# Expert rows added to the residual rows in HBM by an accumulating scatter

### Which function is being tuned?

```python
x = x + ga1 * _merge_heads(attn, conv_y, gate_b, g_attn_out, g_conv_out, w_out)
h = _rms_norm(x, g_norm2) * (1.0 + sc2) + sh2
x = x + ga2 * _hier_moe(h, w_rg, b_rg, w_re, b_re, w_eg, w_eu, w_ed)   # two experts' rows per token
...
y_prompt = _rms_norm(xp, g_final) * (1.0 + scp) + shp
y_sample = _rms_norm(xs, g_final) * (1.0 + scs) + shs
```

### What does the change do?

expert_rows_scratch (four half rows for each token) gives way to sum_rows_scratch (two for each token). ScalarE's queue stores the residual rows of the prompt there after each tile of h2, and SyncE's queue stores zeros in the rows of the samples early in the kernel. The scatters write with an add in the DMA, at the same row numbers as the gathers, and each waits until the one before has landed, since two experts may add to one row. The first waits for the residual rows and zeros. The last stage loads one row of 1024 for each token, already summed, in place of two, and the eight adds of the prompt tiles and one of the samples fall away. The sample rows are treated first.

```diff
--- before.py
+++ after.py
@@ -63,7 +63,7 @@
         q_rows_dram = nc.dram_tensor("q_rows_scratch", [B, HW], F32, kind="Internal").ap()
         h2_dram = nc.dram_tensor("h2_scratch", [2 * (T + B), D // 2], F32, kind="Internal").ap()
         rows_dram = nc.dram_tensor("sample_rows_scratch", [4, B, D], F32, kind="Internal").ap()
-        y_dram = nc.dram_tensor("expert_rows_scratch", [4 * (T + B), D // 2], F32, kind="Internal").ap()
+        sum_dram = nc.dram_tensor("sum_rows_scratch", [2 * (T + B), D // 2], F32, kind="Internal").ap()
 
 
 
@@ -215,7 +215,7 @@
         lg = view(R_h, 3524, [5, NG + NE])
 
         slot_is = view(R_t, 2048, [2, 5, P])
-        vals = view(R_sc, 2048, [2, 5, 3 * NE])
+        vals = view(R_sc, 2048, [2, 5, 2 * NE])
         oh = view(R_sc, 3008, [2, 5, NE])
         both = view(R_sc, 3328, [5, NE])
         both_sum = view(R_t, 3392, [5, NE])
@@ -239,7 +239,6 @@
         weights = view(R_m, 320, [NE])
         g_idx = view(R_m, 32, [NE]).bitcast(I32)
         mark = view(R_m, 96, [1])
-        s_idx = view(R_m, 64, [NE]).bitcast(I32)
 
         exp_w = [tuple(view(r, lo, [2048]) for lo in (0, 2048, 4096)) for r in (R_q, R_kv, R_w, R_cm)] \
             + [(view(R_sc, 0, [2048]), view(R_kv, 6144, [2048]), view(R_kv, 8192, [2048]))]
@@ -901,7 +900,7 @@
                 for t in range(a, b):
                     for c in range(2):
                         m = P if t < NT else B
-                        last = nc.tensor.matmul(bank[2][:, 0:3 * NE], slot_is[0:m, c, t, :], vals[0:m, c, t, :],
+                        last = nc.tensor.matmul(bank[2][:, 0:2 * NE], slot_is[0:m, c, t, :], vals[0:m, c, t, :],
                                                 start=(c == 0 and t == 0), stop=(c == 1 and t == NT))
                 return last
 
@@ -1320,6 +1319,9 @@
                 act.wait_ge(S["h2_ready"], i + 1)
                 act.dma_start(h2_dram[t * 2 * P:t * 2 * P + 2 * n, :].rearrange("(p a) d -> p (a d)", a=2),
                               h_row[i % 2][0:n, :]).then_inc(h2_out[i % 2], 16)
+                if t < NT:
+                    act.dma_start(sum_dram[t * 2 * P:(t + 1) * 2 * P, :].rearrange("(p a) d -> p (a d)", a=2),
+                                  x_r[:, t, :]).then_inc(S["vec_loaded"], 16)
 
             def rows_turned(i):
                 n = P if LATE[i] < NT else B
@@ -1420,12 +1422,11 @@
 
 
             act.wait_ge(S["y_all"], 1)
-            for b in range(B):
-                mine = y_dram[4 * (T + b):4 * (T + b + 1), :].rearrange("(a h) (s c) -> (h s) a c", a=2, c=P)
-                act.dma_start(y_s[B * b:B * (b + 1), :, :], mine).then_inc(yg_loaded[4], 16)
+            act.dma_start(y_s[:, 0, :], sum_dram[2 * T:2 * (T + B), :].rearrange("r (s c) -> (r s) c", c=P))\
+                .then_inc(yg_loaded[4], 16)
             for t in range(NT):
-                act.wait_ge(S["x1_ready"], t + 6)
-                step(nc.scalar.activation(junk2[:, :], x_r[:, t, :], ACT.Square, accum_out=ssq[:, t:t + 1]))
+                act.wait_ge(yg_loaded[t], 32)
+                step(nc.scalar.activation(junk2[:, :], y_g[t][:, 0, :], ACT.Square, accum_out=ssq[:, t:t + 1]))
                 nc.scalar.activation(ssq[:, t:t + 1], ssq[:, t:t + 1], ACT.Sqrt, bias=eps[:, 0:1], scale=1.0 / D)\
                     .then_inc(S["norm_sqrt"], 1)
                 if t == 2:
@@ -1862,9 +1863,7 @@
 
                 for c in range(2):
                     step(V.tensor_tensor(one(7 + c, a, b), one(4 + c, a, b), one(6, a, b), ALU.mult))
-                    step(V.tensor_scalar(one(9, a, b), tok2[:, a:b], 2.0, 2.0 * c - FAR, ALU.mult, ALU.add))
-                    for k, v in ((1, 9), (2, 7 + c)):
-                        V.tensor_tensor(vals[:, c, a:b, k * NE:(k + 1) * NE], oh[:, c, a:b, :], wide(v, a, b, NE), ALU.mult)
+                    V.tensor_tensor(vals[:, c, a:b, NE:2 * NE], oh[:, c, a:b, :], wide(7 + c, a, b, NE), ALU.mult)
                     step(V.tensor_tensor(vals[:, c, a:b, 0:NE], oh[:, c, a:b, :], wide(10, a, b, NE), ALU.mult))
 
             def ranks(a, b, done):
@@ -1889,9 +1888,8 @@
 
             def read_tables(done):
                 V.tensor_scalar(g_idx[:, :], bank[2][:, 0:NE], far_half[:, 0:1], None, ALU.add)
-                V.tensor_scalar(s_idx[:, :], bank[2][:, NE:2 * NE], far_half[:, 0:1], None, ALU.add)
                 rows = bank[2][:, 0:NE]
-                V.tensor_copy(weights[:, :], bank[2][:, 2 * NE:3 * NE]).then_inc(S["half_ready"], 1)
+                V.tensor_copy(weights[:, :], bank[2][:, NE:2 * NE]).then_inc(S["half_ready"], 1)
                 dve.wait_ge(S["half_ready"], done + 1)
                 V.scalar_tensor_tensor(tabs_s[:, :], rows, 2.0 * T - FAR, weights[:, :], ALU.is_ge, ALU.mult)
                 return V.scalar_tensor_tensor(tabs[:, :], rows, 2.0 * T - FAR, weights[:, :], ALU.is_lt, ALU.mult)
@@ -2031,25 +2029,18 @@
             dve.wait_ge(S["mod_spread"], 14)
             dve.wait_ge(S["mod_scaled"], 6)
 
-            def last_residual(t):
-                y = y_g[t][:, 0, :]
-                dve.wait_ge(yg_loaded[t], 32)
-                step(V.tensor_tensor(x_r[:, t, :], x_r[:, t, :], y, ALU.add))
-                V.tensor_tensor(x_r[:, t, :], x_r[:, t, :], y_g[t][:, 1, :], ALU.add).then_inc(S["x1_ready"], 1)
-
             def last_norm(t):
                 dve.wait_ge(S["norm_sqrt"], t + 6)
                 step(V.reciprocal(rstd[:, t:t + 1], ssq[:, t:t + 1]))
                 y = y_g[t][:, 1, :]
-                step(V.scalar_tensor_tensor(y, x_r[:, t, :], rstd[:, t:t + 1], scf_p[:, :], ALU.mult, ALU.mult))
+                step(V.scalar_tensor_tensor(y, y_g[t][:, 0, :], rstd[:, t:t + 1], scf_p[:, :], ALU.mult, ALU.mult))
                 V.tensor_tensor(y, y, shf_p[:, :], ALU.add).then_inc(S["fin_ready"], 1)
 
             def sample_residual():
 
                 x, ga = rows_s[:, 0, :], rows_s[:, 1, :]
                 dve.wait_ge(S["x_loaded"], 48)
-                dve.wait_ge(yg_loaded[4], 16 * B)
-                step(V.tensor_tensor(y_s[:, 0, :], y_s[:, 0, :], y_s[:, 1, :], ALU.add))
+                dve.wait_ge(yg_loaded[4], 16)
                 step(V.tensor_tensor(y_s[:, 0, :], y_s[:, 0, :], ga, ALU.mult))
                 step(V.tensor_tensor(x, x, y_s[:, 0, :], ALU.add))
                 step(V.tensor_tensor(sq_s[:, :], x, x, ALU.mult))
@@ -2061,13 +2052,9 @@
                 step(V.scalar_tensor_tensor(y_s[:, 1, :], rows_s[:, 0, :], rstd_s[:, 0:1], rows_s[:, 3, :], ALU.mult, ALU.mult))
                 V.tensor_tensor(y_s[:, 1, :], y_s[:, 1, :], rows_s[:, 2, :], ALU.add).then_inc(S["h_row_ready"], 1)
 
-            last_residual(0)
-            last_residual(1)
+            sample_residual()
             last_norm(0)
-            sample_residual()
-            last_residual(2)
             last_norm(1)
-            last_residual(3)
             last_norm(2)
             sample_norm()
             last_norm(3)
@@ -2191,13 +2178,12 @@
                                                bounds_check=2 * (T + B) - 1, oob_is_err=False)
 
             def scatter(s, col):
-                return pool.indirect_dma_start(y_dram, bass.IndirectOffsetOnAxis(col, 0), y_e[s][:, :], None,
-                                               bounds_check=4 * (T + B) - 1, oob_is_err=False)
+                return pool.indirect_dma_start(sum_dram, bass.IndirectOffsetOnAxis(col, 0), y_e[s][:, :], None,
+                                               bounds_check=2 * (T + B) - 1, oob_is_err=False, compute_op=ALU.add)
 
             def columns(e):
 
-                G.tensor_copy(e_cols[:, 0:1], g_idx[:, bass.ds(e, 1)])
-                return G.tensor_copy(e_cols[:, 1:2], s_idx[:, bass.ds(e, 1)])
+                return G.tensor_copy(e_cols[:, 0:1], g_idx[:, bass.ds(e, 1)])
 
             def hold(steps_done):
 
@@ -2215,7 +2201,11 @@
                     gather(e % 4, g_idx[:, e:e + 1]).then_inc(xe_loaded[e % 4], 16)
                 if e >= 4:
                     pool.wait_ge(S["y_ready"], e - 4 + 3)
-                    scatter(e % 4, s_idx[:, e - 4:e - 3]).then_inc(y_stored[e % 4], 16)
+                    if e == 4:
+                        pool.wait_ge(S["vec_loaded"], 16 * (6 + NT + 2))
+                    else:
+                        pool.wait_ge(y_stored[(e - 1) % 4], 16 * ((e - 5) // 4 + 1))
+                    scatter(e % 4, g_idx[:, e - 4:e - 3]).then_inc(y_stored[e % 4], 16)
             count = pool.value_load(max_count[0:1, 0:1], min_val=0, max_val=2 * (T + B))
             with pool.If(count > cap):
                 pool.sem_inc(S["ov_held"], 1)
@@ -2229,7 +2219,7 @@
                         gather(0, e_cols[:, 0:1]).then_inc(xe_loaded[0], 16)
                         pool.wait_ge(S["y_ready"], n + 3)
                         hold(3 * (n - NE) + 3)
-                        scatter(0, e_cols[:, 1:2]).then_inc(y_stored[0], 16)
+                        scatter(0, e_cols[:, 0:1]).then_inc(y_stored[0], 16)
```

(8 more changed lines are left out.)

### What does the profiler show before the change?

The page is one execution under the profiler, slowest core; times in us unless marked ns, Lnnn a source line. Parts: engine busy times, 40 slices in busy tenths (PEclk is TensorE's granted clock), DMA queues, the critical chain, the costliest instruction groups (busy, mean ns, idle before and its releaser), DMA issues.

```text
span 898.3 us, 9756 instructions
## 1 busy us (share of the span) xinstructions
PE 764.2 (85%) x3872; PEld 361.6 (40%) x3872; DVE 532.6 (59%) x659; ACT 171.3 (19%) x359; POOL 260.4 (29%) x271
## 2 busy tenths in 40 slices
PE   4979999789999999998997897858999888879720
PEld 1623333234444443334432434335555555545400
DVE  3196896878489997598799812561333222222238
ACT  3200211021131233132301210322111111111002
POOL 2462124334244342222355400002232212212100
PEclk9889999999999995585599798658999999999975
DMA  8999599998988999999989937655999999999733
GB/s 347 396 409 406 208 352 362 416 417 339 369 306 293 385 376 419 386 399 419 370 307 416 421 122 302 258 214 196 410 408 410 411 409 411 410 410 406 282 151 155
DMA packets 67140, 311.80 MB, mean 347 GB/s; under 512 B 12195, under 2 KB 12687, under 8 KB 42006
## 3 DMA queue, kind: packets, MB, share of 16 engines
q1 hardware_dynamic: 39994, 161.11, 45.6%
q0 software_dynamic: 24496, 145.65, 41.1%
q10 hardware_dynamic: 2604, 4.40, 1.3%
HBM read 304.42 MB, written 14.98 MB: 356 GB/s over the span
## 4 chain that ended last, share of the span: by engine, by line
PE 42%; DMA 25%; DVE 22%; issue 5%; SPq 3%; ACT 2%; POOL 1%; ACTq 0%; POOLq 0%; DVEq 0%
PE bank L556 8%; DVE R_kv L1512 6%; PE bank L974 6%; DMA R_kv<-in_w_expert_up_dram 5%; DVE R_sc L1514 5%; PE bank L521 4%; DMA R_kv<-in_cache_v_dram,kv_index 4%; PE bank L811 3%; PE bank L998 3%; DMA R_w<-in_w_expert_up_dram 3%; DMA R_q<-in_w_expert_up_dram 3%; DMA R_cm<-in_w_ada_dram 3%; DMA R_cm<-in_w_expert_up_dram 3%; PE bank L394 2%; DMA R_kv<-in_w_ada_dram 2%
## 5 line engine op out<-in xcount | busy, mean ns | idle before, releaser
L556 PE MATMUL bank<-R_h,R_w 128*128 128x512 f32 x320 | 145.2, 603 | 0.0
L1514 DVE TENSOR_REDUCE R_sc<-R_kv 128x32 f32<-128x2048 f32 x61 | 139.5, 2286 | 2.1
L2132 POOL DMA_INDIRECT R_kv<-in_cache_k_dram,kv_index x61 | 86.2, 1413 | 171.0 <-DVE R_sc L1514 102.5
L1512 DVE TENSOR_TENSOR R_kv<-R_kv,R_m 128x2048 f32<-128x2048 f32 x53 | 121.3, 2289 | 16.0 <-DMA R_kv<-in_cache_k_dram,kv_index 15.9
L2132 POOL DMA_INDIRECT R_kv<-in_cache_v_dram,kv_index x59 | 64.8, 1098 | 125.5 <-DVE R_sc L1514 65.6
L556 PEld LDWEIGHTS bank<-R_h,R_w 128*128 128x128 f32 x320 | 59.3, 192 | 76.5 <-issue 75.4
L2194 POOL DMA_INDIRECT expert_rows_scratch<-R_h,R_m x32 | 32.1, 1004 | 186.6 <-DVE R_h L1988 186.6
L521 PE MATMUL bank<-R_kv,R_sc 128*8 128x512 f32 x472 | 72.9, 705 | 12.9 <-DMA R_kv<-in_cache_v_dram,kv_index 12.9
L1979 DVE COPY R_h<-bank 128x128 f32<-128x128 f32 x32 | 9.3, 292 | 103.0 <-PE bank L990 103.0
L1983 DVE SCALAR_TENSOR_TENSOR R_h<-bank,R_m 128x512 f32<-128x512 f32 x32 | 24.0, 751 | 72.1 <-PE bank L998 72.1
L976 PE MATMUL bank<-R_kv,R_h 128*64 128x256 f32 x208 | 49.0, 390 | 0.0
(11 more groups left out here) (377 smaller groups left out, 1267.5 us busy)
## 6 DMA issues: line engine op xcount, KB each, us to landing
R_cm<-in_w_ada_dram SPq DMA_DIRECT2D x19, 1024.0 KB, 9.5
R_kv<-in_w_expert_up_dram SPq DMA_DIRECT2D x13, 1024.0 KB, 22.9
R_kv<-in_w_expert_down_dram SPq DMA_DIRECT2D x13, 1024.0 KB, 22.5
R_w<-in_w_in_dram SPq DMA_DIRECT2D x12, 1024.0 KB, 11.8
R_w<-in_w_ada_final_dram SPq DMA_DIRECT2D x8, 1024.0 KB, 9.5
R_q<-in_w_expert_gate_dram SPq DMA_DIRECT2D x7, 1024.0 KB, 16.1
R_q<-in_w_expert_up_dram SPq DMA_DIRECT2D x7, 1024.0 KB, 22.6
R_q<-in_w_expert_down_dram SPq DMA_DIRECT2D x7, 1024.0 KB, 21.8
```

Source lines behind the costliest of these rows:

```text
L556: last = nc.tensor.matmul(out, l, r, start=(k == 0), stop=(k == KD - 1))
L1512: V.tensor_tensor(keys[:, :, :], keys[:, :, :], spread(q, [P, CH, HW]), ALU.mult).then_inc(S["k_products"], 1)
L1514: V.reduce_sum(scores[:, b, s * CH:(s + 1) * CH, :], keys.rearrange("p r (h d) -> p r h d", h=H), AX.X)\
L2132: pool.indirect_dma_start(kv_flat[ring_slot[g]][:, :], None, k_rows if kind == "k" else v_rows, bass.IndirectOffsetOnAxis(kv_index[:, n:n ...
```

### How fast was the old version?

| | us |
|---|---|
| median of 3 runs | 896.72 |
| lowest, highest | 895.13, 905.35 |
| span of the profiled execution | 898.3 |
| PE busy | 764.2 |
| DVE busy | 532.6 |
| POOL busy | 260.4 |
| ACT busy | 171.3 |

### What did the forecast say?

The prediction took DMA transfers to bound the expert stage and a serial chain the tail: 896.7 - 9.8 (tail) + 9 (reads) + 2 (last scatter) + 1 (stores) + 2 (order) = about 901 us, range 887 to 922.

### What happened to the run time?

New time over old: 1.0165, so slower.

The changed kernel took 913.35 us (median of 4 runs, 908.43 to 918.55) beside 897.65 us for the kernel before. The ratio is 1.0165, with a 95% interval of 1.010 to 1.0229: slower by about 15 us. The profiled execution after has a span of 907.5 us, beside 898.3 before.

A forecast was written before the change was run, and what follows sets the result against it.

The forecast's parts named there:

- The last stage: Tail: half the first load and two adds gone, end near 885.4 instead of 895.23 us, 9.8 us saved.
- the first scaling: Tail: starts near 873.9 us instead of 877.71, with a load of about 3.5 us and two adds gone.
- The reads of the destination: Expert stage: about 4 MB more, 10 us of engine time, some 9 of it before the last weights land.
- The last scatter's landing: On the chain before the tail: 2.60 us should become about 5, +2 us.
- The order: Expert stage: each scatter waits for the one before, so scatters set the pace in part; some 2 us likeliest.
- The landing of 8 or 9 us: Expert stage: with the read, a scatter's landing may rise to this from 6.6 us.
- the 7.8 us of an expert: Expert stage: about the time an expert takes, 3 MB at 411 GB/s, against which the landing is set.
- The stores of residual rows from ScalarE's queue: Writing 2 MB falls where bandwidth is free, but the issues stand in ScalarE's order: +1 us.
- The way to the faster side: Expert stage: read costs no engine time, landing under 7.8 us; about 889 us, or 887; faster by over 1% 0.14.

### Why was the prediction right in direction, and which term was too small?

The forecast was 901 us, in a range of 887 to 922; measured were 913.35, slower by 1.65%. The likeliest outcome was put within 1% (0.46), and the one that came, slower by over 1%, second (0.40). The balance was seen rightly: a shorter last stage against dearer scatters in a stage that the transfers fill. The costs were put too low, above all that of the order.

The main cause: an accumulating scatter reads its destination, which takes time from the DMA engines just where the weights need all of it (15 us), and it lands so late that scatters put in order by their landings become the slowest thing in the stage (8 us). From the start of the first scatter to that of the last, the changed kernel took 262.1 us in place of 238.8. With plain writes in place of the adds, and the rest of the change as it is, the order too, this stretch was 240.5 us, and the whole kernel took 0.9858 of the time before: without the add the change would have paid.

- The last stage was forecast 9.8 us shorter, by the eight adds and half the load. It is 10.1 us shorter (21.2 us for 31.3), and step by step as forecast: the first scaling came 6.6 us after the first load's start, where 6.7 were reckoned.
- The reads of the destination were forecast at 9 us, as 4 MB at the rate of the other indirect transfers (10 us, where the figures give 10.7). With the add alone, no order and the old last stage, GpSimd's queue took 4.0 points more of the engines, the last weights landed 11.5 us later, the stretch of scatters grew by 14.9 us, and the kernel took 1.021 of the time before. The mechanism was right, the size too low by 2.5 us at the weights and 6 at the scatters. In the kernel before, one gather more for each expert, of as many rows, gave a ratio of 1.0165 and a stretch of 253.3 us for the add's 253.7, so a read of that size is about what the add costs. The match isn't exact, as the extra gathers also waited for one another (65.9 us of GpSimd's time), and the add alone, unlike them, made the experts' own gathers land later (7.5 us for 6.8). The Trainium skill ("Collectives: The Full Stack", section "The bandwidth ceiling: the fold count and why AG ≠ RS ≠ AR") says of reduce-scatter, another use of adding transfers, that it is slow by needing two source reads, not by the add. The extra gather agrees with it: 12.8% of the engines beside 12.9% for the add.
- The last scatter's landing was forecast 2 us longer; it is 1.9 (4.48 for 2.60 us). Both are counted from the start of GpSimd's instruction, which itself takes 0.57 us longer with the add (1577 ns for 1007).
- The order was forecast at 2 us. This is the step that failed, by its size. The landing of 8 or 9 us was right (8.1), and so, nearly, the 7.8 us of an expert (measured 7.7 a scatter). But the almost 1 us from a landing to the start of the next scatter was left out, and the 2 us were not worked out from the difference. With the add alone a scatter took 8.2 us (253.7 over 31). With the order on top, 26 scatters ran at 9.05 us each, which is 23 us more, and the last five, behind the weights, at 5.35 us each, which gives 14 us back: 8 net. It is paid behind the weights: these had all landed 234 us after the first scatter (239 with the add alone, 227 before), and the last scatter started 28 us later (15 with the add alone, 12 before). With two chains in place of one, adds and last stage unchanged, the stretch fell from 262.1 to 254.2 us and the ratio to 1.0031, from 1.0165 and 1.0207 in two comparisons. By the profiles the order costs 8 us, by the times 12 to 16; the profiled runs of the changed kernel (907.5 and 906.2 us of span) were among its quicker ones, and reached the first scatter 4 to 6 us sooner than that of the two chains (619.8 and 618.0 for 623.6). Whether its other runs lacked this lead isn't shown. Nor do the stages of two chains quite add up: 15 and 2 us lost and 10 gained make 7 us, and the times show 3. So 8 us is the order's cost in the profiled stretch, and its cost in the time is open between that and 16. The order costs nothing without the add: with it alone the ratio was 0.9996.
- The stores of residual rows from ScalarE's queue were forecast at 1 us. Nothing of it shows: the first scatter came at 618.0 to 625.0 us in kernels that have them, and at 621.8 to 625.6 in those that don't.
- The way to the faster side, a read that takes no engine time, is refuted by the share, 12.9% for 8.9%. (Its times were reckoned a little low: 896.7 - 9.8 + 2 + 1 is 889.9 and not 889, and 888.4 with the two costs halved.)

The gain of 10 us did come. By the profiles the add took 15 us back, its order 8 and the last landing 2: a net loss of 15 us, and the medians differ by 15.7.

### What carries over to other kernels?

An add in a transfer is a read of the destination as well: as a first estimate, price it as a gather of as many rows, and in a stage where the DMA engines are full expect that to come out as time. Where transfers are put in order by their landings, compare landing plus issue, at the load of the stage, with the pace that the work would have without the order, but with its other costs; multiply the difference by the number of transfers that run under that load, and take off what the rest gain behind it. Here landings in order of 6.6 us were free and ones of 8.1 us were not. If such an order is needed, two buffers with a chain each took away the 8 us of it that the profile shows. The run with two chains left the adding of the second buffer out of the last stage, so what that would cost isn't measured.

### What did the runs show of the hardware?

- The profile's megabytes leave out an accumulating transfer's read: 4.66 MB in 150 us with the add beside 4.96 without, at 12.9% of the engines beside 8.9%, and 4160 packets beside 3179.
- The instruction itself takes longer on GpSimd: 1577 ns for an accumulating scatter, 1007 ns for a plain one.
- Alone, an accumulating scatter lands in 4.5 us and a plain one in 2.6; beside the weights, in 8.1 and 6.6. The experts' gathers beside it land later as well: 7.6 us for 6.9 between 625 and 868 us.
- In the changed kernel TensorE had a granted clock of 0.90 between 750 and 800 us (0.97 before): part of its time was at the lower of its two levels, 1.2 in place of 2.4 GHz. It now waits for gathered rows in between (36.2 us in 20 waits); that this is the reason isn't shown.
